# Modulation products in four column groups and in pairs, and half of a long convolution summed in a PSUM bank

## The chip, the cores and the metric

The kernel runs on one core of one Trainium2 chip, in one launch, with all inputs in float32. The metric is the device time of the whole launch in microseconds (us); the median of three executions is given. A core has TensorE (PE: matmuls, its weight loads are listed as PEld), VectorE (DVE), ScalarE (ACT), GpSimd (POOL) and SyncE (SP, which here only issues transfers), and 16 DMA engines.

## The reference

The whole computation is a chain of transformer-like blocks on 512 tokens of width 1024. The change lies in the front part of the first block alone:

```python
mod = adaln(c, w_ada[i], b_ada[i])            # silu(c) @ w_ada + b_ada: 1024 -> 6144, split in six
mod_c = adaln(c_ctx[None, :], w_ada[i], b_ada[i])
hc = modulate(rmsnorm(ctx, norm1_w[i]), mod_c[0], mod_c[1])     # h * (1 + scale) + shift
pc = hc @ w_in[i][:, :COL_Z]                  # 256 context tokens
h = modulate(rmsnorm(x, norm1_w[i]), mod[0], mod[1])
proj = h @ w_in[i]                            # 512 tokens
glu = proj[..., COL_GLU:COL_GATE]
u = glu[..., :CONV_DIM] * jax.nn.sigmoid(glu[..., CONV_DIM:])
u = dwconv(u.reshape(bsz * n_seg, seg_len, CONV_DIM), lp['conv_dw_w'], lp['conv_dw_b'])   # 31 taps
xbc = jax.nn.silu(dwconv(proj[..., COL_XBC:COL_DT], lp['ssm_conv_w'], lp['ssm_conv_b']))  # 5 taps
dt = jax.nn.softplus(proj[..., COL_DT:COL_Z] + lp['ssm_dt_bias'])
```

A state space scan, the merge, several MLPs, a second and a third block follow, each in a stage of its own. Nothing of them is changed.

## The kernel before

Channels lie on the 128 partitions in blocks (8 blocks for a width of 1024), tokens along the free dimension. `Front` is the first of the stages. Each stage ends with a barrier of all engines, and the next one's transfers are issued behind it.

**Weight products.** All large products go through `Flow`. A unit is one output block of 128 columns of a weight matrix: 512 KB of weights, loaded into one of four slots (`RING`). ScalarE rounds the weights to a high part (`split_high`), VectorE computes the low part (`split_low`), and TensorE multiplies three times (high by low, low by high, high by high) for each of 8 row blocks: 24 matmuls of 512 columns. The high parts have two buffers, so the high part of unit n + 2 can be made only when unit n is multiplied, and its low part comes after that; VectorE therefore has to serve each unit in time. The results lie in PSUM banks of a ring of five (`banks[0:5]`), and a bank is used again when ScalarE or VectorE has emptied it.

**Order of the units.** First eight pairs `gate`, `value` (the GLU), then 16 `x` units and 8 `b` units, each with a second product for the 256 context tokens (24 matmuls of 256 columns, in a bank of its own), one `dt` and 8 `c` units. The engines' queues go through this list in the same order. Between them stand the late modulation units `ada`: 8 among the `x`, 4 among the `b`, and 4 at the end of the stage.

**Modulations.** One `ada` unit computes 256 of the 6144 modulation columns. The stationary operand is a block of `cond` (128 rows; its first two columns are silu(c) and silu(c_ctx), the rest zero, 64 columns in all), the moving operand 256 columns of `w_ada` in plain float32. The eight row blocks k go alternately to the lower and the upper 64 partitions of one bank. ScalarE copies the bank out (`keep_modulation`), and two small matmuls with a chooser `sel` add up the halves and turn them into columns of `mod` (`columns`). The first eight (`first_modulation`) run before any weight product: they give shift and scale of the tokens. All eight have to be done before the tokens are scaled; ScalarE and VectorE then make high and low parts of the scaled tokens block by block, and the first `gate` unit takes them as they come.

**Long convolution.** 31 taps over segments of 64 tokens for 8 channel blocks. Blocks 0, 2, 4 and 6 are summed by GpSimd from products that ScalarE makes. Blocks 1, 3, 5, 7 are VectorE's: one instruction for a tap, `u = tap * w + u` with `u` in SBUF, four taps behind each `gate` or `value` unit, two behind each `x` or `b`, three behind an `ada`, one behind others (`long_conv`). Two blocks are summed in alternation, so that an instruction never waits for the one just before it. Each finished block of `u` is stored by SyncE after all weights of the stage are issued.

**Short convolution.** Behind each `x`, `b` and `c` unit ScalarE writes the center tap and VectorE adds four taps, which it reads from the PSUM bank (`short_conv`); the silu of a unit is ScalarE's, one unit later, and the results of the `b` and `c` units are stored in pairs by ScalarE's queue.

## Time and profile before

| | |
|---|---|
| executions | 3745.32, 3745.45, 3743.51 us; median 3745.32 |
| profiled execution | span 3744.2 us from the first to the last instruction; no time of its own is given beside the span |
| stage `Front` | from the start to about 461 us; the next stage's first instruction is at 466.9 us |
| TensorE busy over the span | 96% |
| mean granted TensorE clock | 0.983 of full |

The profile gives busy time for each engine, the waits with what released them, and a timeline. Start times in it are microseconds from the start of the span. A fraction "PEclk" is the mean granted TensorE clock over a stretch: 1.00 is 2.4 GHz, and as there are only the levels 1.2 and 2.4 GHz, 0.92 says that the lower one held for 16% of the time. Durations of instructions that follow closely overlap a little, so that the distance of two starts is the better price.

### The profile page before, as it was taken

The page shows a single profiled execution, that of the slowest core. Times are in us where ns is not written, and L with a number is a line of the kernel's source. Part 1 is how long each engine was busy: PE and PEld are TensorE (multiplying, and loading weights), DVE is VectorE, ACT ScalarE, POOL GpSimd, SP SyncE. Part 2 cuts the span into 40 slices and gives each one's busy share as a digit, 9 for nine tenths or more (in the row PEclk, how much of TensorE's full clock was granted, in tenths as well). Part 3 has the DMA queues.
Part 4 walks back from the last instruction along what each step waited for, and adds up shares of the span by engine and source line. Part 5 has one row for each costly group of instructions (what it writes and reads, how often), then busy time and mean ns, then how long its engine had stood idle before and what let it go on. Part 6 is the DMA issues. An engine that isn't in the chain of part 4 may idle for free. (4 is left out here: it accounts for less than half of the span.)

```text
span 3744.2 us, 49253 instructions
## 1 busy us (share of the span) xinstructions
PE 3592.0 (96%) x20305; PEld 2949.0 (79%) x20305; DVE 2115.6 (57%) x2807; ACT 1511.4 (40%) x2402; POOL 460.8 (12%) x379
## 2 busy tenths in 40 slices
PE   8899889989899999999989999999999999999999
PEld 6788777778688878887768778887987888776887
DVE  5999668865543454445576564444354654456743
ACT  5464377643332332222453343223352322255322
POOL 3574032300000000002112000000000000054000
PEclk9999989999999999999999999999999999999999
DMA  6234454333233333333330133333232333411332
GB/s 196 74 120 140 156 163 133 99 107 95 80 96 97 99 92 96 97 98 94 89 90 3 37 113 95 99 94 106 81 89 76 94 99 93 136 57 40 96 96 85
DMA packets 597254, 364.79 MB, mean 97 GB/s; under 512 B 16775, under 2 KB 578775, under 8 KB 596519
## 3 DMA queue, kind: packets, MB, share of 16 engines
q1 hardware_dynamic: 592439, 349.91, 31.7%
q10 hardware_dynamic: 4592, 11.73, 0.8%
q8 instruction: 161, 2.64, 0.3%
q14 instruction: 62, 0.51, 0.1%
HBM read 345.70 MB, written 15.89 MB: 97 GB/s over the span
## 5 line engine op out<-in xcount | busy, mean ns | idle before, releaser
L1220 PE MATMUL later_bank<-arena 128*128 128x512 f32 (+1 forms) x6792 | 1438.8, 373 | 19.3 <-DVE arena L1192 15.3
L1220 PEld LDWEIGHTS later_bank<-arena 128*128 128x128 f32 x6792 | 1195.7, 189 | 256.6 <-DVE arena L1192 24.7
L1184 ACT ACTIVATE arena<-arena 128x1024 fp32r<-128x1024 f32 (+2 forms) x550 | 570.4, 1037 | 1593.8 <-PE later_bank L1220 768.4
L1220 PE MATMUL middle_bank<-arena 128*128 128x512 f32 x4944 | 1141.4, 392 | 24.6 <-DVE arena L1192 16.4
L1220 PEld LDWEIGHTS middle_bank<-arena 128*128 128x128 f32 x4944 | 928.0, 188 | 239.5 <-DVE arena L1192 25.1
L1192 DVE TENSOR_TENSOR arena<-arena 128x1024 fp32r<-128x1024 f32 (+2 forms) x550 | 686.9, 1249 | 592.8 <-ACT arena L1184 590.9
L1220 PE MATMUL front_bank<-arena 128*128 128x512 f32 (+3 forms) x1776 | 355.3, 361 | 17.5 <-DVE arena L1192 13.0
L1220 PEld LDWEIGHTS front_bank<-arena 128*128 128x128 f32 (+1 forms) x1776 | 296.7, 191 | 70.6 <-DVE arena L1192 14.8
L1391 POOL TENSOR_TENSOR arena<-arena 128x512 f32<-128x512 f32 x120 | 180.7, 1506 | 141.4 <-ACT arena L1636 124.8
L1220 PE MATMUL ssd_bank<-arena 128*128 128x512 f32 x576 | 147.5, 408 | 5.2 <-DVE arena L1192 5.2
L1220 PEld LDWEIGHTS ssd_bank<-arena 128*128 128x128 f32 x576 | 109.4, 194 | 29.4 <-DVE arena L1192 5.9
L1782 DVE SCALAR_TENSOR_TENSOR arena<-arena,columns 128x512 f32<-128x512 f32 x120 | 129.3, 1132 | 4.3
L1759 DVE SCALAR_TENSOR_TENSOR arena<-front_bank,columns,arena 128x510 f32<-128x510 f32 (+1 forms) x224 | 126.4, 623 | 2.7 <-ACT arena L1567 1.7
L3002 POOL MEMSET arena<- 128x512 f32 x1 | 0.5, 527 | 982.3 <-PE middle_bank L1220 982.3
L511 ACT ACTIVATE arena<-arena 128x128 f32<-128x128 f32 x256 | 81.3, 388 | 15.4 <-DMA arena<-scratch_cum 15.2
L1636 ACT ACTIVATE arena<-arena,columns 128x512 f32<-128x512 f32 x120 | 78.5, 719 | 4.3 <-POOLq L1392 2.9
L566 DVE TENSOR_TENSOR arena<-arena 128x512 f32<-128x512 f32 x64 | 75.2, 1229 | 3.5 <-ACT arena L514 3.2
L2411 POOL TENSOR_SCALAR arena<-arena,small 128x128 f32<-128x128 f32 (+3 forms) x64 | 68.5, 1082 | 51.6 <-DVE small L2584 51.6
L2400 POOL MEMSET arena<- 16x512 f32 x1 | 0.5, 514 | 566.7 <-PE later_bank L1220 566.7
L2309 DVE TENSOR_TENSOR arena<-later_bank,arena 128x512 f32<-128x512 f32 x32 | 22.1, 692 | 78.1 <-PE later_bank L1220 78.1
L2273 ACT ACTIVATE arena<-arena 128x512 f32<-128x512 f32 x32 | 20.2, 632 | 111.7 <-DVEq L2304 111.7
L842 PEld LDWEIGHTS branch_bank<-arena 64*64 64x64 f32 x1792 | 55.4, 135 | 8.7 <-issue 7.3
(462 smaller groups left out, 3163.6 us busy)
## 6 DMA issues: line engine op xcount, KB each, us to landing
arena<-in_w_in SPq DMA_DIRECT2D x114, 512.0 KB, 3.8
arena<-in_ffn_w_gate SPq DMA_DIRECT2D x76, 512.0 KB, 3.7
arena<-in_ffn_w_up SPq DMA_DIRECT2D x76, 512.0 KB, 3.7
arena<-in_w_mlp SPq DMA_DIRECT2D x64, 512.0 KB, 3.9
arena<-in_w_ada SPq DMA_DIRECT2D x48, 512.0 KB, 5.3
arena<-in_ffn_w_down SPq DMA_DIRECT2D x48, 512.0 KB, 3.9
arena<-scratch_cum SPq DMA_DIRECT2D x64, 256.0 KB, 5.4
arena<-in_gm_w_in SPq DMA_DIRECT2D x32, 512.0 KB, 3.9
```

The lines of the kernel that those rows point to most:

```text
L511: ins = act.activation(seg[:, k, c, :], seg[:, k, c, :], ACT.Relu, scale=-1.0, bias=cum[:, c, h:h + 1])
L566: dve.tensor_tensor(mix[:, k, :, :], seg[:, k, :, :], cbm[k // R], ALU.mult).then_inc(mixes, 1)
L842: ins_ = pe.matmul(out[p, block_of(h)], left[p, h, :], right[p, h, :], start=True, stop=True)
L1184: act.activation(self.high[q % self.AHEAD][:, 0:kb * cols], self.raw[g % RING][:, 0:kb * cols], ACT.Copy).then_inc(self.high_done, 1)
L1192: dve.tensor_tensor(self.low[g % RING][:, 0:kb * cols], self.raw[g % RING][:, 0:kb * cols], self.high[q % self.AHEAD][:, 0:kb * cols].bitc ...
L1220: ins = pe.matmul(out, still, moving, start=first and n_pass == 0, stop=last and n_pass == 2)
L1391: order.then(pool.tensor_tensor(self.u[:, b, :], self.u[:, b, :], self.prod[:, m % self.PRODUCTS, :], ALU.add))
L1636: act.activation(self.prod[:, p % self.PRODUCTS, :].rearrange("p (s t) -> p s t", s=NSEG), tap, ACT.Copy, scale=column(core, "conv_dw_w", ...
L1759: ins = dve.scalar_tensor_tensor(dst, src, w, dst, ALU.mult, ALU.add)
L1782: ins = dve.scalar_tensor_tensor(out, tap, w, out, ALU.mult, ALU.add)
L2309: dve.tensor_tensor(self.whole[:, n, :], flow.bank(up, n), self.whole[:, n, :], ALU.mult).then_inc(flow.emptied["dve"], 1)
L2411: pool.tensor_scalar(buf, buf, self.rden[:, m % NJ:m % NJ + 1], None, ALU.mult).then_inc(self.normed, 1)
```

## The change

- `cond` has 32 columns instead of 64, and the four row blocks of a step go to four groups of 32 partitions of the bank. `sel` adds up four groups. This is so for all 24 modulation units.
- The first eight modulation units come in the order 0, 4, 1, 5, 2, 6, 3, 7: each pair gives shift and scale of two token blocks. Their columns go alternately to two PSUM banks. VectorE computes shift and scale pair by pair, and ScalarE and VectorE make the operands of two blocks at a time, the first two pairs ahead of the last modulations. TensorE waits for the fourth pair before the first unit. Four transfers of small parameters instead of three are issued ahead of each of the first modulations' weights.
- VectorE's four blocks of the long convolution are summed one after the other in a PSUM bank of their own (bank 4, which served as the second modulation bank before); only the last tap writes to SBUF. Each tap waits for the one before it. The order of the GLU blocks is 0 to 7, and a block's taps begin when that block is there.
- `Flow` has four banks instead of five, and the turns of the tokens use four.
- The stores of `u` are issued by SyncE behind the weights of the fourth `c` unit, ahead of the last four `c` and the last four `ada`. The silu and the store of the last `c` unit come behind the first of the last four `ada`.

```diff
-    GLU_ORDER, POOL_B, DVE_PAIRS = (0, 1, 3, 2, 5, 7, 4, 6), (0, 2, 4, 6), ((1, 3), (5, 7))
+    GLU_ORDER, POOL_B, DVE_B = (0, 1, 2, 3, 4, 5, 6, 7), (0, 2, 4, 6), (1, 3, 5, 7)
+    FIRST_ORDER = (0, 4, 1, 5, 2, 6, 3, 7)
...
-        self.ada_banks, self.mod_bank = self.banks[5:7], self.banks[7]
+        self.ada_banks, self.mod_banks = self.banks[5:7], (self.banks[7], self.banks[4])
+        self.mod_bank, self.conv_bank = self.mod_banks
...
-        self.flow = Flow(st, arena, self.RING_AT, self.banks[0:5], [j for kind, n, j in units])
+        self.flow = Flow(st, arena, self.RING_AT, self.banks[0:4], [j for kind, n, j in units])
...
-            for tile, row, count, col, ap in islice(later, 3 if n >= 2 else 0):
+            for tile, row, count, col, ap in islice(later, 4 if n >= 2 else 0):
...
-        flow.load(sp, [j for kind, n, j in self.units[2:]])
+        last = [kind for kind, n, j in self.units].index("c") + 4
+        flow.load(sp, [j for kind, n, j in self.units[2:last]])
         for b in range(DB):
...
             sp.dma_start(self.u_dram[:, b:b + 1, :], self.u[:, b:b + 1, :]).then_inc(self.u_sent, 16)
+        flow.load(sp, [j for kind, n, j in self.units[last:]])
...
-                rows = slice(64 * (k % 2), 64 * (k % 2) + 64)
-                ins = pe.matmul(self.half(i)[rows, :], self.cond[:, 4 * part + k, :], w[:, k, :], start=part == 0 and k < 2, stop=part == 1 and k >= 2)
+                ins = pe.matmul(self.half(i)[GROUP * k:GROUP * (k + 1), :], self.cond[:, 4 * part + k, :], w[:, k, :], start=part == 0, stop=part == 1)
...
+        def modulated(pair):
+            act.wait_ge(self.mod_ready, pair + 1)
+            for k in (2 * pair, 2 * pair + 1):
+                act.activation(self.high[:, k, :], self.normed[:, k, :], ACT.Identity, ...).then_inc(self.rounded, 1)
+                if k >= self.SCALED_BY_VECTOR:
+                    act.activation(self.normed[:, k, :], self.normed[:, k, :], ACT.Identity, ...).then_inc(self.whole, 1)
         for i in range(self.FIRST_ADA):
             self.keep_modulation(act, i)
+            if i in (3, 5):
+                modulated((i - 3) // 2)
         flow.split_high(act, 0)
...
+        modulated(2)
+        modulated(3)
+        flow.split_high(act, 1)
...
             if kind == "ada":
                 self.keep_modulation(act, i, j)
+                if i == self.first_tail:
+                    self.silu(act, XB + 2 * BB - 1)
...
+        modulated(0)          # VectorE: shift and scale of a pair
+        modulated(1)
+        operands(0)           # VectorE: whole and low part of the pair's two blocks
         for k in range(1, tiles):
...
+        operands(1)
+        modulated(2)
         flow.split_low(dve, 0)
+        operands(2)
+        modulated(3)
+        operands(3)
+        flow.split_low(dve, 1)
...
-                ins = dve.scalar_tensor_tensor(out, tap, w, out, ALU.mult, ALU.add)
+                order.wait(self.mark)
+                if k == CONV_K - 1:
+                    dve.scalar_tensor_tensor(by_segment(self.u[:, b, :]), tap, w, sums, ALU.mult, ALU.add).then_inc(self.v_conv, 1)
+                else:
+                    self.mark = order.tick(dve.scalar_tensor_tensor(sums, tap, w, sums, ALU.mult, ALU.add))
```

## Rows read from the trace of the kernel before

**Rows 1.** The page's first line: the span.

```profile
span 3744.2 us, 49253 instructions
```

**Rows 2.** Busy time by stretch, all engines; the first column is the stretch's length.

```profile
42.40:52.00 9.60, 9.31 (x29) 6.81 (x30) 6.97 (x11) 7.69 (x11) 0.00 (x0) 0.73 0.03 9
80.00:167.00 87.00, 76.37 (x325) 61.83 (x324) 80.27 (x76) 38.47 (x58) 50.79 (x32) 0.92 0.26 73
167.00:300.00 133.00, 130.45 (x789) 110.39 (x788) 131.09 (x166) 87.38 (x144) 97.26 (x66) 1.00 0.39 120
```

**Rows 3.** Waits of TensorE, 80 to 167 us: engine, line, released by, total, times, longest.

```profile
PE front_bank L1220 <- DVE arena L1192: 9.5, 4, 3.2
PE front_bank L1220 <- DVE arena L1714: 1.1, 1, 1.1
```

**Rows 4.** Waits of TensorE, 167 to 400 us.

```profile
PE front_bank L1220 <- DVE arena L1192: 3.5, 3, 1.5
```

**Rows 5.** Busy time of L1782 alone, the long convolution's taps, by stretch.

```profile
80.00:167.00 87.00, 49.05 (x42) 0.92 0.26 73
167.00:300.00 133.00, 51.08 (x42) 1.00 0.39 120
```

**Rows 6.** Timeline: VectorE's taps in a row (start, length, line, operation).

```profile
89.05 6.87 DVE L1782 SCALAR_TENSOR_TENSOR arena<-arena,columns 128x512 f32<-128x512 f32 x4
105.36 2.73 DVE L1782 SCALAR_TENSOR_TENSOR arena<-arena,columns 128x512 f32<-128x512 f32 x4
430.63 3.10 DVE L1759 SCALAR_TENSOR_TENSOR arena<-front_bank,columns,arena 128x510 f32<-128x510 f32 x4
```

**Rows 7.** Shortest, median and longest of the two lines, in ns.

```profile
L1782 DVE SCALAR_TENSOR_TENSOR arena<-arena,columns x120: 737/751/1850, 85.5 to 395.4; 128x512 f32<-128x512 f32 x120
L1759 DVE SCALAR_TENSOR_TENSOR arena<-front_bank,columns,arena x224: 462/733/752, 167.3 to 449.6; 128x510 f32<-128x510 f32 x56, 128x511 f32<-128x511 f32 x56
```

**Rows 8.** Timeline around one x unit, 245 to 260 us.

```profile
248.03 4.27 DVE L1759 SCALAR_TENSOR_TENSOR arena<-front_bank,columns,arena 128x510 f32<-128x510 f32 x8
252.45 3.56 DVE L1782 SCALAR_TENSOR_TENSOR arena<-arena,columns 128x512 f32<-128x512 f32 x2
255.93 2.30 DVE L1192 TENSOR_TENSOR arena<-arena 128x1024 fp32r<-128x1024 f32 x1
258.29 8.61 PE L1220 MATMUL front_bank<-arena 128*128 128x512 f32 x48 [1.50 <-DVE arena L1192]
```

**Rows 9.** Timeline: float32 matmuls in one, two and four parts of the array.

```profile
505.70 3.72 PE L480 MATMUL ssd_bank<-arena 128*128 128x256 f32 x16 [0.38 <-DVEq L583]
457.98 1.95 PE L1491 MATMUL front_bank<-arena 128*64 128x256 f32 x16
1966.55 1.16 PE L813 MATMUL branch_bank<-arena 64*64 64x64 f32 x64 [0.70 <-ACT arena L939]
```

**Rows 10.** Timeline of the start, 36 to 68 us.

```profile
36.30 1.95 PE L1474 MATMUL front_bank<-arena 128*64 128x256 f32 x16
38.18 1.22 PE L1502 MATMUL front_bank<-small,arena 128*128 128x2 f32 x8
39.88 2.93 ACT L1541 ACTIVATE arena<-arena,mod,small 128x512 fp32r<-128x512 f32 x4 [0.19 <-DVE small L1685]
42.43 7.56 PE L1220 MATMUL front_bank<-arena 128*128 128x512 f32 x21 [3.03 <-DVE arena L1694]
50.25 17.31 PE L1220 MATMUL front_bank<-arena 128*128 128x512 f32 x75 [0.26 <-DVE arena L1694]
```

**Rows 11.** Transfers of the first modulations' weights, issue to landing.

```profile
L1353 SPq DMA_DIRECT2D arena<-in_w_ada x16: 389/390/507, 1.3 to 27.0; - x16
DMA to landing us min/median/max: 4.5/5.3/9.4
```

**Rows 12.** Waits of TensorE, 445 to 470 us.

```profile
PE ssd_bank L428 <- PEq L84: 5.9, 1, 5.9
PE front_bank L1491 <- DMA arena<-in_w_ada: 2.6, 2, 2.0
```

More of the change, by code:

```diff
@@ L1361, in sync @@
             else:
-                sp.wait_ge(self.v_conv, [c for pair in self.DVE_PAIRS for c in pair].index(b) + 1)
+                sp.wait_ge(self.v_conv, self.DVE_B.index(b) + 1)
             sp.dma_start(self.u_dram[:, b:b + 1, :], self.u[:, b:b + 1, :]).then_inc(self.u_sent, 16)
+        flow.load(sp, [j for kind, n, j in self.units[last:]])
         sp.wait_ge(self.u_sent, 16 * DB)
@@ L1489, in modulation @@
             for k in range(4):
-                rows = slice(64 * (k % 2), 64 * (k % 2) + 64)
-                ins = pe.matmul(self.half(i)[rows, :], self.cond[:, 4 * part + k, :], w[:, k, :], start=part == 0 and k < 2, stop=part == 1 and k >= 2)
+                ins = pe.matmul(self.half(i)[GROUP * k:GROUP * (k + 1), :], self.cond[:, 4 * part + k, :], w[:, k, :], start=part == 0, stop=part == 1)
             ins.then_inc(flow.products, 1)
@@ L1674, in vector, with modulated, operands @@
             dve.wait_ge(self.turned, m + 1)
-            dve.tensor_copy(self.normed[:, k, :], self.banks[m % 5][:, :]).then_inc(self.taken, 1)
+            dve.tensor_copy(self.normed[:, k, :], self.banks[m % self.TURN_BANKS][:, :]).then_inc(self.taken, 1)
+        both = lambda name, k, n: column(core, name, k, n).unsqueeze(2).to_broadcast([P, n, 2])
+        by_part = lambda ap: ap.rearrange("p (s k q) -> p s k q", s=2, q=2)
+        biases = column(core, "b_ada", 0, 2 * DB).rearrange("p (s k) -> p s k", s=2)
+        mod1 = by_part(core.mod[:, 0:2 * DB, :].rearrange("p n q -> p (n q)"))
+        def modulated(pair):
+            now = slice(2 * pair, 2 * pair + 2)
+            dve.wait_ge(self.mod_done, 2 * pair + 2)
+            order.then(dve.tensor_tensor(mod1[:, :, now, :], by_part(self.mod_banks[pair % 2][:, 0:4 * DB])[:, :, now, :],
+                                         biases[:, :, now].unsqueeze(3).to_broadcast([P, 2, 2, 2]), ALU.add))
+            dve.scalar_tensor_tensor(self.scale[:, now, :], mod1[:, 1, now, :], 1.0, both("norm1_w", 2 * pair, 2), ALU.add, ALU.mult).then_inc(self.mod_ready, 1)
+            dve.wait_ge(self.mod_ready, pair + 1)
+        def operands(pair):
+            for k in (2 * pair, 2 * pair + 1):
+                dve.wait_ge(self.rounded, k + 1)
+                if k < self.SCALED_BY_VECTOR:
+                    order.then(dve.tensor_scalar(self.normed[:, k, :], self.normed[:, k, :], self.scale[:, k, 0:1], core.mod[:, k, 0:1], ALU.mult, ALU.add))
+                else:
+                    dve.wait_ge(self.whole, k - self.SCALED_BY_VECTOR + 1)
+                dve.tensor_tensor(self.low[:, k, :], self.normed[:, k, :], self.high[:, k, :].bitcast(F32), ALU.subtract).then_inc(self.ready, 1)
+        dve.wait_ge(self.taken, 1 + 2 * DB)
+        modulated(0)
+        modulated(1)
+        operands(0)
         for k in range(1, tiles):
@@ L1678, in vector @@
             dve.wait_ge(self.turned, m + 1)
[L1679 to L1696 removed]
+            dve.tensor_copy(core.columns[:, k * P:(k + 1) * P], self.banks[m % self.TURN_BANKS][:, 0:P]).then_inc(self.taken, 1)
+        operands(1)
+        modulated(2)
+        flow.split_low(dve, 0)
+        operands(2)
+        modulated(3)
+        operands(3)
+        flow.split_low(dve, 1)
         dve.wait_ge(self.padded, 3)
         taps, glus = 0, 0
[L1699 removed]
         for kind, i, j in units:
```

89 lines of the change are left out of this document (35 added, 54 removed).

## The prediction

> **What bounds the kernel now.** I read the page first: TensorE is busy for 96% of the span of 3744.2 us [rows 1], so what counts is where it waits, where its clock is low, and which of its own work can go. Everything the diff touches runs in the first 461 us, so I then asked for busy time by stretch of that stage, and for TensorE's waits in it. Four places come out.
>
> First, the GLU stretch, 80 to 167 us. TensorE is busy for 76.37 of 87 us, its granted clock is 0.92, and VectorE is busy for 80.27 us [rows 2]. TensorE's waits there are 9.5 + 1.1 = 10.6 us, all for VectorE [rows 3], nearly all for the low part of the next weights (L1192). A clock of 0.92 between 1.2 and 2.4 GHz is 0.16 of 87 us at the lower level, 14 us, in which half the work is lost: 7.0 us. The stretch so loses 17.6 us, and TensorE's own need is 87 - 17.6 = 69.4 us.
>
> Second, the x and b units. TensorE is busy for 130.45 of 133 us there, and VectorE for 131.09 [rows 2]; TensorE waits 3.5 us in all up to 400 us [rows 4]. Both are full. One x unit shows the cycle: VectorE needs 4.27 us for the short convolution, 3.56 for two taps and 2.30 for the low part, and the product starts 1.50 us late [rows 8].
>
> Third, the start: the last two of the first modulations end at 38.2, their columns at 39.4, and the first product starts at 42.43, is starved (21 matmuls in 7.56 us), and runs on from 50.25 [rows 10], with a clock of 0.73 [rows 2]. Fourth, the end: 2.6 us of waits for the last modulations' weights, and 5.9 us between the stages [rows 12].
>
> The timeline tells why VectorE is full. Four taps take 2.73 us at 105 us, but 6.87 at 89 us [rows 6]; the distance of two starts is (2.73 - 0.74) / 3 = 0.66 us in the one, and (6.87 - 1.78) / 3 = 1.70 in the other. The median is 751 ns and the longest 1850 [rows 7]. The 42 taps of the GLU stretch take 49.05 us [rows 5]: with n long ones, 0.66 (42 - n) + 1.70 n = 49.05 gives n = 20. The long ones lie where GpSimd sums its blocks (it is busy for 50.79 of the 87 us). The short convolution, of the same operation and width but with one operand in PSUM, is never longer than 752 ns in 224 instructions, GpSimd at work or not [rows 7].
>
> **The change, part by part.**
>
> *Taps in PSUM.* No VectorE instruction before has both an input and its output in PSUM. Bounds: below, the undisturbed SBUF distance of 0.66 us; above, two passes through one bank, 2 x 0.75 = 1.50. I take the nearest row, the short convolution of the c units, where each instruction waits for the one before it as the new taps do: (3.10 - 0.75) / 3 = 0.78 us [rows 6]. The new wait is thus priced in: 0.78 instead of 0.66 for an undisturbed tap, 0.78 instead of 1.70 for a disturbed one. The 42 taps of the GLU stretch fall from 49.05 to 32.8 us, and VectorE's load from 80.3 to 64.1, below TensorE's 69.4. It no longer sets the pace. Of the 17.6 us I give back 15: L1192 itself has two SBUF inputs and still doubles to 2.30 us now and then [rows 8]. In 167 to 300 us the taps fall from 51.08 [rows 5] to 32.8, VectorE from 131.1 to 112.8, and the waits of 3.5 us [rows 4] go.
>
> The Trainium skill, VectorE: DVE Perf Modes, section on the TRN2 errata, gives a PSUM source 120 fixed cycles against 58 for an SBUF one, which speaks against the move: by it each tap would cost some 0.06 us more, 2.7 us of VectorE time in the GLU stretch. The trace disagrees: 0.73 to 0.75 us with a PSUM source, 0.74 and more without [rows 7]. By the page the load would be 66.8 us, still under 69.4, and the sum perhaps 1 us smaller.
>
> *Four column groups.* 16 float32 matmuls of 256 columns take 3.72 us in the whole array and 1.95 in two halves; the 64 small ones in four quadrants take 1.16, that is 16 steps of about 0.07 us with four running in each [rows 9]. So groups do run together. Bounds: nothing gained (1.95), or half the steps. 1.95 is 7 steps of 0.216 and a last of 0.43; four groups leave 3 steps and the last, 1.08 us, a gain of 0.87. I take it. For the 12 `ada` among x and b, where TensorE is full, that is 10.4 us. The first eight are costed with the start, the last four with the end.
>
> The Trainium skill, TensorE: Matmul & The Clock Gate, Part 3, has three column tiles at 2.38 times the speed of one, not 3. At that ratio four would reach 3.17, 3.72 would become 1.17 us, and the 12 would give 9.4 instead of 10.4. The trace's own ratio for two is 1.91.
>
> *Four banks.* An x unit takes two, so unit n + 2 now waits until the short convolution of unit n has emptied its first bank. From the end of unit n: high part 1.05, low part 1.23 or 2.30, then up to 4.27, so 6.6 or 7.6 us, against the 8.61 us of unit n + 1 [rows 8]. It fits. Without the cover each of the 24 units would pay; I put 1 us for those where a long low part meets an `ada`'s three taps. For x and b together: 10.4 + 3.5 - 1 = 13 us.
>
> *The start.* The larger groups of parameters issue the middle weights later, yet as many transfers stand ahead of the last, which is issued at about 27.0 as before, and the queue then needs 4.5 to 9.4 us [rows 11]; I put its landing at 34.5. Half a modulation (0.5) and the columns (1.2, as 38.18 to 39.4 [rows 10]) lead to 36.2. Then ScalarE's queue holds: the high part of the first weights 1.05, four passes over the third pair's two blocks at 2.93 / 4 = 0.73 [rows 10], so 40.2; VectorE's last low part and the fourth pair's shift and scale, 0.8. TensorE waits for that pair and starts at 41.0 instead of 42.43, but with six blocks of eight ready. It has been idle for 4 us, longer than the 3.03 before, so its clock will drop again; with 24 matmuls partly at 0.43 us I end the first unit at 48 to 50, against 50.9 (three matmuls behind 50.25). Gain 2, from -1 to 4.
>
> *The end.* With the product steps shorter, each load of the last four `ada` is issued sooner, but they are partly bound by their landing (2.6 us of waits [rows 12]), which grows where the products shrink. Four times 0.87 is 3.5; I keep 2.8 of it, bounds 1 and 4. The eight stores of `u` stand in SyncE's queue ahead of the weights of the last four c units. They wait for taps of VectorE that by the counts end with the fifth b unit (52 by the end of the GLU, 56 in x, the rest in b); four slots of weights, 20 us of product, cover them, so nothing. If a tap were late, SyncE would hold the weights and TensorE would stand. With these stores and the last silu gone from the end, the gap of 5.9 us shrinks to a plain change of stage: 2 us, bounds 0 and 3.
>
> *Sum.* 15 + 13 + 2 + 2.8 + 2 = 34.8 us. Against the profiled span of 3744.2 that is 3709.4; the median of the executions lies 1.1 above the span (3745.3), so 3710.5, and I say 3711. The next stage begins at a low clock already; I put that at 0, within 4.
>
> **The rivals.**
>
> *Column groups overlap no better than halves.* For it: the trace has four only as quadrants of half the rows. Against it: in all of its tiled rows as many matmuls run together as there are parts. It takes away 10.4 of x and b, 1.5 of the end and 0.5 of the start: 3723.
>
> *VectorE's relief is half given back.* The chain makes each tap wait, and four banks tie TensorE to the short convolution; a lag that formerly cost nothing now costs. For it: VectorE's remaining load of 64.1 in 69.4 leaves 5 us, and 7.6 in 8.61 leaves 1. Then the GLU loses some 8 of its 15 and x and b 5 of 13: 3724.
>
> *A tap that reads and writes one bank is slow, and the kernel slower.* Place: L1782's successor. At 1.50 us the 84 taps of both stretches cost 126 us instead of 100.1 [rows 5], 26 more; VectorE is the bound there, so TensorE waits 26 us more and the `ada` gain in x and b is hidden. Start, end and gap keep 6.8. That is 3745.3 + 26 - 6.8 = 3764.5. It decides from 84 (p - 1.19) = 6.8, p = 1.27 us for a tap. Against it: 0.75 us for reads of PSUM that write SBUF [rows 7].
>
> *The change moves VectorE's time but TensorE gets nothing*, as the clock falls for other gaps: only the certain terms stay, about 3735.
>
> **How the numbers follow.** Forecast 0.66, no better overlap 0.10, relief half given back 0.14, slow taps 0.05, clock 0.05. The forecast's own range is 3700 to 3720: GLU 9 to 17.6, start -1 to 4, end and gap 1 to 7, next stage 4 either way, not all at once. With the two middle rivals the range is 3699 to 3727. 0.2%, 7.5 us, is about what separates a difference from none in a measurement of this kernel. Only the slow taps lie beyond it on the other side: faster 0.93, same 0.02, slower 0.05.
>
> **What the profile will show.** Taps of 0.73 to 0.75 us with none above 0.8, at distances of 0.78; VectorE under 68 us in the GLU stretch and TensorE's waits for L1192 under 3 us; modulation groups of 16 at about 1.08 us, with starts in fours; the first product at about 41 us; the stage's end some 33 us earlier. I am wrong if taps last over 1 us, if matmuls still start in twos, or if new waits for emptied banks appear at the x units.

## The result, and the profile after

The changed kernel takes 3728.55 us (median of 4 runs, 3725.46 to 3730.49), the kernel before 3745.39 (4 runs, 3743.51 to 3748.58): ratio 0.9952, 95% interval 0.9941 to 0.9964. It is faster by 16.8 us. The forecast was 34.8 us faster, 3711, with a range of 3699 to 3727. The sign was right and the size was twice what came. The profiled execution has 3730.49 us of its own and a span of 3728.4.

The page and the views that answer to the rows of before: first the page's first line and its row of the taps (in section 5: instructions, busy us and mean ns, idle before).

```profile
span 3728.4 us, 49265 instructions
...
L1819 DVE SCALAR_TENSOR_TENSOR front_bank<-arena,columns,front_bank 128x512 f32<-128x512 f32 x116 | 87.6, 755 | 7.2 <-DVE arena L1790 0.7
```

Busy time by stretch, columns as in [rows 2]: the GLU stretch, which now ends near 155, and x and b behind it.

```profile
80.00:155.00 75.00, 73.02 (x337) 60.76 (x336) 65.75 (x79) 40.18 (x60) 52.59 (x34) 0.98 0.32 85
155.00:290.00 135.00, 128.99 (x805) 109.14 (x804) 114.38 (x176) 89.01 (x149) 88.57 (x68) 1.00 0.39 121
```

The taps have 755 ns each, and none is long ([rows 7] had up to 1850). TensorE is busy for 73.02 of 75 us in the GLU stretch at a clock of 0.98, where it was 76.37 of 87 at 0.92. In x and b VectorE is no longer full (114 of 135, before 131 of 133), yet TensorE is busy for less of it than before, 128.99 of 135 against 130.45 of 133. Its waits from 155 to 400 us say why; L1790 is the short convolution, which empties the banks of an x or b unit.

```profile
PE front_bank L1220 <- DVE arena L1790: 9.7, 14, 1.0
```

The waits from 425 to 450 us answer to [rows 12].

```profile
PE front_bank L1498 <- DMA arena<-in_w_ada: 5.4, 3, 2.0
PE ssd_bank L428 <- PEq L84: 1.7, 1, 1.7
```

And the start, which answers to [rows 10]: rows of TensorE, ScalarE and VectorE around the last of the first modulations, some left out, then the first product. L1700 and L1702 make the fourth pair's shift and scale.

```profile
35.80 1.94 PE L1482 MATMUL front_bank<-arena 128*32 128x256 f32 x16
37.66 1.01 PE L1512 MATMUL front_bank<-small,arena 128*128 128x2 f32 x4
38.61 1.93 PE L1482 MATMUL front_bank<-arena 128*32 128x256 f32 x16
40.47 1.87 PE L1512 MATMUL front_bank<-small,arena 128*128 128x2 f32 x8
40.95 1.05 ACT L1184 ACTIVATE arena<-arena 128x1024 fp32r<-128x1024 f32 x1
...
44.91 0.69 DVE L1712 TENSOR_TENSOR arena<-arena 128x512 fp32r<-128x512 f32 x1 [0.72 <-ACT arena L1551]
45.52 0.16 DVE L1700 TENSOR_TENSOR mod<-front_bank,columns 128x8 f32<-128x8 f32 x1
...
45.98 6.37 PE L1220 MATMUL front_bank<-arena 128*128 128x512 f32 x21 [3.64 <-DVE small L1702]
```

Where the time went shows best in points that both traces have. The kernels of the experiments are in the same table. "Unit 1" is the start of the second x unit's context half, "ada" the start of the first and of the twelfth modulation among x and b, "tail" that of the first of those at the end, "next" the next stage's first matmul (us from the span's start).

| kernel | first product | unit 1 | ada 1 | ada 12 | tail | next |
|---|---|---|---|---|---|---|
| before | 42.43 | 166.44 | 169.41 | 384.72 | 446.36 | 466.99 |
| changed | 45.98 | 154.06 | 157.02 | 370.34 | 431.72 | 448.97 |
| groups_only | 42.21 | 168.98 | 171.94 | 389.08 | 449.88 | 469.81 |
| four_banks_only | 43.11 | 167.79 | 170.75 | 392.89 | 454.53 | 474.10 |
| psum_taps_only | 42.73 | 152.59 | 155.55 | 368.48 | 430.12 | 449.46 |
| centre_first | 44.25 | 153.14 | 156.10 | 357.17 | 420.78 | 438.64 |
| centre_act_only | 46.47 | 155.57 | 158.53 | 368.66 | 431.04 | 448.63 |
| centre_dve_only | 43.98 | 152.91 | 155.87 | 385.59 | 454.40 | 472.38 |
| start_early | 40.74 | 148.95 | 151.91 | 365.31 | 426.63 | 444.00 |
| both | 40.28 | 148.26 | 151.22 | 352.29 | 417.48 | 434.55 |
| centre_old_start | 40.59 | 150.47 | 153.43 | 354.50 | 418.05 | 436.06 |
| warm | 40.70 | 147.07 | 150.03 | 351.11 | 414.70 | 431.42 |

The front stage ends 18.0 us earlier than before. By parts: the start loses 3.5, from there to unit 1 it gains 124.0 - 108.1 = 15.9, the eleven pairs of x and b units from the first to the twelfth modulation gain 215.3 - 213.3 = 2.0, the c units 0.3, the tail from its first modulation to its last columns (14.7 us before, 15.6 now) loses 0.9, and the gap to the next stage gains 4.2. Of the 18.0 us the profiled executions differ by 15.8 at the end. A difference of 1 or 2 us comes up in the later stages, which are the same in all kernels: centre_first is 28.4 us ahead of before at "next" and 29.5 at the last matmul.

Each row of the table is one execution, and the start scatters most. The changed kernel, centre_first, centre_act_only and centre_dve_only have the same start, yet their first product comes between 43.98 and 46.48 and their unit 1 between 152.91 and 155.57. A difference of 2 us at the start is therefore not a result by itself.

So one part of the change, x and b, came to 2 us of a forecast 13. The forecast had 34.8 us at this point, so 16.8 are missing: 11 of them here, 5.5 at the start, 3.7 in the tail, less 3.4 that the GLU stretch, the gap and the c units gave more.

### The profile page after: what moved, and what is told of

Same layout as the page of the kernel before. It is cut to its first block and busy times, and to the rows that moved or that the text cites. A ratio compares the mean times of both kernels' runs of the same rounds, so it can differ in the third digit from the quotient of the medians.

```text
span 3728.4 us, 49265 instructions
## 1 busy us (share of the span) xinstructions
PE 3577.1 (96%) x20305; PEld 2936.6 (79%) x20305; DVE 2073.9 (56%) x2813; ACT 1510.1 (41%) x2402; POOL 445.4 (12%) x379
## 5 line engine op out<-in xcount | busy, mean ns | idle before, releaser
L1220 PE MATMUL later_bank<-arena 128*128 128x512 f32 (+1 forms) x6792 | 1439.2, 373 | 19.3 <-DVE arena L1192 15.1
L1220 PE MATMUL middle_bank<-arena 128*128 128x512 f32 x4944 | 1142.5, 392 | 23.1 <-DVE arena L1192 14.7
L1399 POOL TENSOR_TENSOR arena<-arena 128x512 f32<-128x512 f32 x120 | 165.5, 1379 | 140.8 <-ACT arena L1652 124.3
L1790 DVE SCALAR_TENSOR_TENSOR arena<-front_bank,columns,arena 128x510 f32<-128x510 f32 (+1 forms) x224 | 126.5, 626 | 2.7 <-ACT arena L1584 1.7
L1819 DVE SCALAR_TENSOR_TENSOR front_bank<-arena,columns,front_bank 128x512 f32<-128x512 f32 x116 | 87.6, 755 | 7.2 <-DVE arena L1790 0.7
L511 ACT ACTIVATE arena<-arena 128x128 f32<-128x128 f32 x256 | 81.3, 388 | 16.6 <-DMA arena<-scratch_cum 16.4
```

Source lines behind the costliest of these rows:

```text
L511: ins = act.activation(seg[:, k, c, :], seg[:, k, c, :], ACT.Relu, scale=-1.0, bias=cum[:, c, h:h + 1])
L1220: ins = pe.matmul(out, still, moving, start=first and n_pass == 0, stop=last and n_pass == 2)
L1399: order.then(pool.tensor_tensor(self.u[:, b, :], self.u[:, b, :], self.prod[:, m % self.PRODUCTS, :], ALU.add))
L1790: ins = dve.scalar_tensor_tensor(dst, src, w, dst, ALU.mult, ALU.add)
L1819: self.mark = order.tick(dve.scalar_tensor_tensor(sums, tap, w, sums, ALU.mult, ALU.add))
```

## The experiments

All times are medians, with the ratio to the kernel before, run on the same chip beside them, and its 95% interval. Where two experiments are compared, the ratios are the safer measure, as not all of them ran on the same chip. Edits are shown against the kernel that is named.

### One part of the change at a time

groups_only, the kernel before with four column groups of 32:

```diff
-                rows = slice(64 * (k % 2), 64 * (k % 2) + 64)
-                ins = pe.matmul(self.half(i)[rows, :], ..., start=part == 0 and k < 2, stop=part == 1 and k >= 2)
+                ins = pe.matmul(self.half(i)[GROUP * k:GROUP * (k + 1), :], ..., start=part == 0, stop=part == 1)
```

> The kernel before with four column groups of 32 in all 24 modulations and nothing else changed. Theory A (in the x and b units of the kernel before VectorE is full, 131 of 133 us, so a modulation that is shorter there mostly turns into waits of TensorE for VectorE; the changed kernel lost its gain in x and b to waits for emptied banks): groups of 16 at 1.07 us, but only some 3 us of the 12 times 0.87 come through, time about 3740. Rival (TensorE alone sets the pace in x and b, and the groups pay in full wherever they stand): 10.4 + 2 or more, time about 3732.

3743.52 us, ratio 0.9993 (0.9984 to 1.0001). That can't be told from no change, and lies nearer to the 3740 of theory A than to the rival's 3732. The profiled execution was the slowest of its 11 (3749.62), so its table row is no measure of the whole, but it shows where the saving went. TensorE's waits between the first and the twelfth modulation were 3.5 us in the kernel before [rows 4] and are now:

```profile
PE front_bank L1220 <- DVE arena L1192: 8.3, 3, 3.5
```

The eleven modulations in this stretch save 9.7 us, but the stretch grows from 215.3 to 217.1. Waits for VectorE take 4.8 us more. The rest lies in the granted clock, which is 0.96 over this stretch where the kernel before has 1.00; it is low in the three places where one of the waits stands (0.91 from 190 to 210 us, 0.83 from 250 to 270 and from 310 to 330). First groups_only, then the kernel before:

```profile
171.94:389.08 217.14, 208.81 (x1273) 177.54 (x1273) 206.31 (x277) 120.44 (x201) 116.82 (x88) 0.96 0.40 125
169.41:384.72 215.31, 211.76 (x1274) 179.42 (x1273) 205.14 (x277) 120.52 (x201) 120.12 (x88) 1.00 0.40 126
```

As this execution is the slowest of the 11, the size is not typical; that the saving did not come through is what the times say too.

four_banks_only, the kernel before with one flow bank less:

```diff
-        self.flow = Flow(st, arena, self.RING_AT, self.banks[0:5], ...)
+        self.flow = Flow(st, arena, self.RING_AT, self.banks[0:4], ...)
```

> The kernel before with four flow banks for five and nothing else changed; taps stay in SBUF. Theory A (a unit's first bank is released too late, because the centre tap and with it the short convolution stand behind the high part of weights whose transfer has not landed): new waits of TensorE for L1759 (the short convolution) of 0.7 us and more per pair of x and b units, some 8 to 12 us, time about 3755. Rival (the fifth bank is hardly used, my prediction's term of 1 us): time 3746.

3751.23 us, ratio 1.0013 (1.0004 to 1.0022), 4.9 us slower. The waits of the same stretch:

```profile
PE front_bank L1220 <- DVE arena L1759: 6.9, 8, 2.1
```

From ada 1 to ada 12 it needs 222.1 us, 6.8 more than before: 3.4 us are waits, the rest TensorE's own work, which takes longer at a granted clock of 0.99 for 1.00. The fifth bank was worth several us, not the one that I had put on it, though less than theory A said.

psum_taps_only, the kernel before with the new long_conv, its bank and the new block order:

```diff
+        self.conv_bank = self.banks[4]
-        self.flow = Flow(..., self.banks[0:5], ...)
+        self.flow = Flow(..., self.banks[0:4], ...)
```

> The kernel before with VectorE's half of the long convolution summed in a PSUM bank (so four flow banks) in the new block order; modulations, start and end as before. Theory A: the GLU stretch gains its 15 to 16 us, x and b pay about 8 us for banks less the 3.5 us of waits that were there, time about 3734. Rival (the banks cost nothing and what is missing in the changed kernel is at its start and in its modulations): 15 + 3.5 gained, time about 3727.

3730.89 us, ratio 0.9953 (0.9940 to 0.9965). This part alone is as fast as the whole change (0.9952). In the table it has reached "next" at 449.46, the changed kernel at 448.97: groups, pairing and the new tail together gave 0.5 us. The time lies between theory A's 3734 and the rival's 3727, and in one point theory A missed: from ada 1 to ada 12 it waits for banks hardly at all.

```profile
PE front_bank L1220 <- DVE arena L1759: 0.5, 2, 0.3
```

With modulations in two halves the four banks cost 0.5 us; with modulations in four groups the same four banks cost 9.4 (9.7 up to 400 us). Both kernels take the same time over this stretch, 212.9 and 213.3 us. Something other than TensorE's own work sets the length.

### What holds the banks

The trace of the changed kernel shows it around one pair of x units (rows of the timeline, some left out). Call the unit that ends at 176.6 U.

```profile
176.63 1.07 PE L1498 MATMUL front_bank<-arena 128*32 128x256 f32 x16
176.73 0.37 SPq L1174 DMA_DIRECT2D arena<-in_w_in  x1
...
178.10 8.58 PE L1220 MATMUL front_bank<-arena 128*128 128x512 f32 x48
...
181.16 1.06 ACT L1184 ACTIVATE arena<-arena 128x1024 fp32r<-128x1024 f32 x1 [3.80 <-DMA arena<-in_w_in]
182.12 0.76 ACT L1584 ACTIVATE arena<-front_bank,columns 128x512 f32<-128x512 f32 x1
182.25 1.23 DVE L1192 TENSOR_TENSOR arena<-arena 128x1024 fp32r<-128x1024 f32 x1 [2.62 <-ACT arena L1184]
...
183.39 4.27 DVE L1790 SCALAR_TENSOR_TENSOR arena<-front_bank,columns,arena 128x510 f32<-128x510 f32 x8
...
187.42 8.60 PE L1220 MATMUL front_bank<-arena 128*128 128x512 f32 x48 [0.74 <-DVE arena L1790]
```

At 176.73, when U's slot in the weights' ring is free, SyncE issues the weights of U+2. (The ring has four slots, and the modulation between the units takes two of them, so that U+2 uses U's.) They land 4.4 us later, at 181.16, and ScalarE's high part of them is first in its order: the centre tap of U (L1584), whose product had been there since 176.6, comes behind it at 182.12. VectorE's low part follows at 182.25, and U's short convolution at 183.39. It empties U's first bank just before its end, and only then does U+2 start, at 187.42. From U's end that is 10.8 us. What covers it is the modulation and its columns, 1.47 us from 176.63 to 178.10, and U+1 with 8.43 us (half of a pair in centre_first below, less the modulation): 9.9 us. The rest, 0.9, is lost in each pair (the row has 0.74 of it as a wait). With a modulation of 1.95 us for 1.07 the cover is 10.8, and nothing is lost, as psum_taps_only shows. The loop of 10.8 and U+2's own 8.5 is 19.3 us per pair, whatever the modulation costs: the 0.88 us that the groups save go into the wait. (Measured from ada 1 to ada 12, a pair is 213.3 / 11 = 19.4 us.)

centre_first breaks the loop by order alone, and makes nothing smaller:

```diff
 # ScalarE, unit loop of the changed kernel
-            flow.split_high(act, j.split0 + 2)
+            if kind not in ("x", "b", "c"):
+                flow.split_high(act, j.split0 + 2)
...
                                bias=column(core, "ssm_conv_b", n)).then_inc(self.centered_c, 1)
+                flow.split_high(act, j.split0 + 2)
 # VectorE, unit loop
-            if kind != "ada":
+            if kind not in ("x", "b", "c", "ada"):
                 flow.split_low(dve, j.split0 + 2)
...
                 self.short_conv(dve, i + {"x": 0, "b": XB, "c": XB + BB}[kind], j)
+                flow.split_low(dve, j.split0 + 2)
```

> The changed kernel, but in the x, b and c units ScalarE takes the centre tap before the high part of the unit after next's weights, and VectorE makes the short convolution before the low part of them. Theory A: the short convolution no longer waits for the landing of weights, the banks come free some 4 us earlier, the 9 us of waits for L1790 fall under 1 us, time about 3720. Rival (the short convolution is late because VectorE is busy with taps, or TensorE only moves the wait to the low part of the weights, L1192): no gain, 3727 to 3730.

3717.08 us, ratio 0.9922 (0.9908 to 0.9935); the interval lies clear below that of the changed kernel. TensorE has no wait at all between ada 1 and ada 12, and the pair takes 18.32 us. The same place in its timeline:

```profile
175.27 0.76 ACT L1585 ACTIVATE arena<-front_bank,columns 128x512 f32<-128x512 f32 x1
175.44 16.92 PE L1220 MATMUL front_bank<-arena 128*128 128x512 f32 x96
...
176.07 4.28 DVE L1793 SCALAR_TENSOR_TENSOR arena<-front_bank,columns,arena 128x510 f32<-128x510 f32 x8 [1.21 <-ACT arena L1585]
...
178.04 1.06 ACT L1184 ACTIVATE arena<-arena 128x1024 fp32r<-128x1024 f32 x1 [1.55 <-DMA arena<-in_w_in]
```

The modulation ended at 175.0, the short convolution runs from 176.07 to 180.35, and the weights land meanwhile. The two products after it run as one row of 96 matmuls. From ada 1 to ada 12 it is 201.1 us, 12.3 less than in the changed kernel and 14.2 less than before: this is the 13 us of the forecast. The order is not free everywhere. From ada 12 to the tail, where the c units have no modulation between them and ScalarE waits for no landing, the stretch grows from 61.4 us to 63.6, nearly all of it one wait for the low part that the changed kernel does not have there:

```profile
PE front_bank L1220 <- DVE arena L1192: 2.7, 2, 2.4
```

A kernel with the new order in the x and b units alone was not run.

The two orders apart. centre_act_only has only ScalarE's half of the edit:

> The changed kernel with only ScalarE's order altered: the centre tap of x, b and c units before the high part of the unit after next's weights; VectorE still makes the low part of those weights before the short convolution. Theory A (what holds the bank is the landing of the weights, which reaches the short convolution through whatever stands ahead of it on either engine): VectorE's low part still waits for the landing, so the waits of some 9 us for L1790 stay and the time stays near 3728. Rival (the late centre tap itself, or ScalarE's load, was the cause): waits under 2 us and the time of centre_first, 3717.

3728.05 us, ratio 0.9955 (0.9943 to 0.9968): nothing gained by the whole time, as theory A has it. Most of the waits stay:

```profile
PE front_bank L1220 <- DVE arena L1792: 5.9, 10, 1.1
```

They are 5.9 us where the changed kernel has 9.4, and ada 1 to ada 12 takes 210.1 us, 3.2 less. So ScalarE's order alone gives about a quarter of the 12.3 us in this stretch; the c units behind it take 1.0 us more in this trace, and in the time nothing is seen of it.

centre_dve_only has only VectorE's half:

> The changed kernel with only VectorE's order altered: the short convolution ahead of the low part; ScalarE still makes the high part of the next weights ahead of the centre tap. Theory A: the centre tap still waits for the landing, so the waits for L1790 and the pair of units at 19.2 to 19.3 us stay and the time is that of the changed kernel, 3728; only both orders together open the loop. Rival (the low part's own 1.2 us on VectorE was the cause): half of the gain or more, 3722 or less.

3750.68 us, ratio 1.0016 (1.0007 to 1.0025), 22 us slower than the changed kernel. Neither expectation had that. One pair shows it:

```profile
195.50 1.06 ACT L1184 ACTIVATE arena<-arena 128x1024 fp32r<-128x1024 f32 x1 [6.70 <-DMA arena<-in_w_in]
196.46 0.76 ACT L1584 ACTIVATE arena<-front_bank,columns 128x512 f32<-128x512 f32 x1
...
197.26 4.28 DVE L1791 SCALAR_TENSOR_TENSOR arena<-front_bank,columns,arena 128x510 f32<-128x510 f32 x8 [3.38 <-ACT arena L1584]
...
201.68 1.22 DVE L1192 TENSOR_TENSOR arena<-arena 128x1024 fp32r<-128x1024 f32 x1
...
202.96 8.61 PE L1220 MATMUL front_bank<-arena 128*128 128x512 f32 x48 [1.45 <-DVE arena L1192]
```

The centre tap still waits for the landing, the short convolution for the centre tap, and now the low part of the landed weights, which the next product needs, waits for the short convolution too. Landing, high part, centre tap, 4.28 us of short convolution and low part stand in one line, and the pair takes 20.9 us, (385.59 - 155.87) / 11; in centre_first it is 201.1 / 11 = 18.3. Over the eleven pairs that is 16.4 us more than in the changed kernel; 7.4 more are lost in the stretch of the c units, from ada 12 to the tail (68.8 us for 61.4). I had seen that the landing reaches the short convolution, and not that it would then reach the product by the longer way. That it is the landing that starts this line, and that both engines' orders must change, is shown the more clearly.

### The start

start_early takes TensorE's wait for the fourth pair away by making that pair's shift and scale earlier:

```diff
 # TensorE, ahead of the unit loop
-        pe.wait_ge(self.mod_ready, DB // 2)
 # VectorE
-        operands(2)
         modulated(3)
+        operands(2)
```

> The changed kernel; TensorE does not wait for the fourth pair's shift and scale ahead of the first product, and VectorE makes that pair's shift and scale before the operands of the third pair. Theory A (two things delay the first product: this wait, 3.6 us, and a low clock from 35 us on that an order of work does not mend): first product near 43.5 in place of 45.98, yet it starves behind the scaled blocks, and it starts at a low clock; context of the first x unit 1 to 2 us earlier, time 3727. Rival (the wait is the whole loss of the start): 3.6 us gained, 3725.

3724.01 us, ratio 0.9946 (0.9933 to 0.9958). In the trace the first product starts at 40.74 in place of 45.98, and unit 1 is 5.1 us earlier. That is more than either theory gave. The medians say 4.5, the ratios 2, with intervals that overlap.

both is centre_first with this edit:

> centre_first and start_early together. Theory A: they lie in different stretches and add, 3717 less 1 to 2: 3715.5. Rival (an earlier first product runs at the low clock and starves, nothing is kept): 3717.

3717.03 us, ratio 0.9924 (0.9910 to 0.9937), the time of centre_first. By the table it is 4.1 us ahead at "next", but its profiled execution is the fastest of five (3710.64; the others lie between 3714.55 and 3719.77). Whether the earlier start keeps anything on top of centre_first these runs don't settle.

centre_old_start is centre_first with the start of the kernel before, groups kept, pairing gone:

> centre_first with the start of the kernel before (all first eight modulations ahead of one shift and scale, parameters in groups of three, five banks for turns), but with four column groups in it: the pairing alone undone. Theory A (the pairing costs more than it gives, since ScalarE's passes between the modulations hold TensorE back and its clock falls for longer): first product near 42, first x unit's context near 141.5 against 143.2, time 3715. Rival (the pairing gains its forecast 2 us, and the late first product is made up for by blocks that are ready): context near 145, time 3719.

3713.32 us, ratio 0.9916 (0.9902 to 0.9929). Against centre_first the first product comes 3.7 us earlier, unit 1 2.7 us earlier. In the traces the pairing as it was written costs these 2.7 us; the intervals of the two times overlap. The groups by themselves are no sure gain at the start: this kernel's first product comes at 40.59, but that of groups_only at 42.21, and the kernel before has 42.43.

The clock has its part. Between 20 and 46 us the granted clock is 0.90 in the kernel before, 0.66 in the changed kernel, 0.87 in both. It falls in two places. One is around the first product; every kernel but warm and best has it. The other comes with the column groups, at 20 to 30 us. Behind the second of the first modulations TensorE makes the columns of the first, which need ScalarE's copy of its bank. In the kernels with two groups TensorE does not wait for that copy. With four it is done sooner and stands idle. Here is this wait in groups_only, then the stretch in groups_only and in the kernel before:

```profile
19.43 0.61 PE L1503 MATMUL front_bank<-small,arena 128*128 128x2 f32 x4 [1.95 <-ACT arena L1513]
```

```profile
20.00:30.00 10.00, 10.00 (x63) 7.51 (x63) 4.86 (x8) 0.77 (x2) 0.00 (x0) 0.50 1.00 339
20.00:30.00 10.00, 10.00 (x88) 7.42 (x84) 6.70 (x11) 0.77 (x2) 0.00 (x0) 1.00 1.02 347
```

In the eight kernels with four groups in which this wait took 1.05 to 1.95 us, the clock from 20 to 30 us is 0.50 to 0.66; in start_early, both and warm, where it took 0.58 to 1.01, it is 1.00, as in the three kernels with two groups. So part of what the groups save at the start goes into the clock: the second turn of the tokens, right behind, takes 5.73 us in the changed kernel and 3.87 in both.

Later in the changed kernel a modulation takes 1.94 us at 35.80 where it took 1.07 at 31.37, which is the lower of the two levels; TensorE had stood 0.95 us ahead of 33.39 and 0.69 us ahead of 35.18. The run warm fills the waits of the second half of the start in the kernel of both:

```diff
 # first_modulation, ahead of its matmuls
+        for _ in range(8 if i >= 4 else 0):
+            pe.transpose(self.half(i)[:, 0:P], self.core.ident[:], self.core.ident[:])
 # ahead of the first product
+        for _ in range(16):
+            pe.transpose(self.half(0)[:, 0:P], core.ident[:], core.ident[:])
```

> The kernel of run both with TensorE kept at work in the waits of its start: eight transposes of the identity into the modulation's own bank ahead of each of the first eight's last four modulations, and sixteen ahead of the first product (they are overwritten; no result uses them). Theory (the low clock around the first product, 39.5 to 46.3 us in that run, follows TensorE's idle times): the granted clock of the stretch 20 to 46 rises from 0.87 to near 1, the first unit ends 2 to 3 us earlier, 3715. Rival (the clock falls whatever TensorE does, or the transposes themselves delay the modulations): no gain or 1 us lost, 3717 to 3718.

The stretch from 20 to 46 us in both, then in warm (columns as in [rows 2]):

```profile
20.00:46.00 26.00, 21.16 (x177) 14.38 (x178) 18.57 (x40) 12.75 (x20) 0.00 (x0) 0.87 0.93 299
```

```profile
20.00:46.00 26.00, 25.59 (x233) 18.91 (x233) 18.18 (x40) 12.65 (x20) 0.00 (x0) 1.00 0.92 300
```

The clock stays at its upper level, and unit 1 comes at 147.07 against 148.26. The time is 3714.89 us, ratio 0.9918 (0.9905 to 0.9932): 2.1 us by the medians, within the intervals. best (below) has the same transposes, and its clock from 20 to 46 us is 0.87 all the same, since it was low ahead of the first of them. Behind that point the two agree. From 29.8 to 60 us, first both, then warm, then best:

```profile
29.80:60.00 30.20, 25.88 (x137) 19.71 (x138) 16.22 (x30) 18.21 (x28) 0.00 (x0) 0.89 0.65 205
29.80:60.00 30.20, 29.35 (x188) 22.39 (x186) 16.84 (x32) 19.23 (x30) 0.00 (x0) 1.00 0.65 202
29.80:60.00 30.20, 29.45 (x209) 22.51 (x208) 18.25 (x37) 18.37 (x27) 0.00 (x0) 1.00 0.63 198
```

That the low clock around the first product went with idle time of TensorE is shown in these two kernels; that filling the idle time is worth anything for the whole kernel is not.

### The end

tail_two moves two of the last four modulations of both among the b units:

```diff
-            units += [("b", n, ...)] + (next_ada() if n % 2 else [])
+            units += [("b", n, ...)] + (next_ada() if n % 2 or n in (2, 4) else [])
```

> The kernel of run both with two of the last four modulations placed behind the third and fifth b units; two stay at the end. Theory (the last four stand on their own and each takes 3.5 to 4 us, for the landing of its weights, not for its products, so column groups give nothing there; among the b units the same weights land behind other work): the stage's tail from the first late modulation to the next stage's first product falls from 17.1 to about 10, each of the two costs 1.5 us among the b units, 3713. Rival (more weights in the ring delay the b units' own, or the next stage waits for the last c unit's stores instead): no gain, 3717.

3710.03 us, ratio 0.9905 (0.9892 to 0.9919), 7 us less than both by the medians and by the ratios, though the ends of the intervals overlap. In its trace the first tail modulation starts at 420.30 and the next stage at 429.15: 8.9 us, against 17.1 in both. The two that were moved add 3.3 us (8.6 us of a b unit and 1.4 for the modulation make steps of 9.98 without a wait):

```profile
298.72 1.07 PE L1497 MATMUL front_bank<-arena 128*32 128x256 f32 x16
299.72 0.61 PE L1511 MATMUL front_bank<-small,arena 128*128 128x2 f32 x4
300.19 8.58 PE L1220 MATMUL front_bank<-arena 128*128 128x512 f32 x48
308.70 1.07 PE L1497 MATMUL front_bank<-arena 128*32 128x256 f32 x16
```

best is tail_two and warm together:

> tail_two and warm together: the changed kernel with the centre tap and the short convolution first, the first product not waiting for the fourth pair, TensorE kept at work in the waits of the start, and two of the last four modulations among the b units. If the gains are separate stretches and add, 3710 less the 2 us of warm: 3708, below both kernels of the study. Rival (the earlier start is given back in the later stages through the clock, as the gain of run warm in its first stage was partly): 3710.

3711.14 us, ratio 0.9901 (0.9884 to 0.9917). It can't be told from tail_two, and its first product came at 43.36 where warm had 40.70, behind a clock of 0.66 from 20 to 30 us. The two are the fastest of the study, 0.95% and 0.99% under the kernel before, and 17 to 19 us under the changed one.

## Why the prediction was wrong, step by step

**Taps in PSUM: right.** Forecast 0.73 to 0.75 us with none above 0.8, and distances of 0.78; measured 742 to 757 ns for 116 taps, with a median of 756, at distances of 0.79 (three taps in 2.34 us at 189.44). VectorE's load in the GLU stretch was to fall below 68 of 87 us and is 65.75 of 75. The forecast gave this stretch a gain of 15 us; the trace has 15.9 from the first product to unit 1, or 14.2 from the end of the first unit, where the forecast's term for the start ends. The rival of a slow tap in one bank did not come, and the clock in this stretch is 0.98, so the rival that the clock takes everything did not come here either; its 3735 had no sum behind it.

**Four column groups: the duration right, its worth in x and b wrong.** 16 matmuls take 1.07 us (forecast 1.08). Against one part of the array [rows 9] that is 3.72 / 1.07 = 3.48 times the speed; by an estimate from the ratio that the Trainium skill has for three column tiles (TensorE: Matmul & The Clock Gate, Part 3) they would have taken 1.17, and the trace disagrees. The rival of groups that overlap no better than halves did not come. But where I wrote "for the 12 `ada` among x and b, where TensorE is full, that is 10.4 us", TensorE was full only by a little. In the kernel before, VectorE was as full, and groups_only gained nothing clear of noise. In the changed kernel the loop of the banks was 19.3 us, TensorE's own pair 19.2 with the old modulations and 18.3 with the new. A saving counts up to the next limit, and this limit was already reached.

**Four banks: this step failed.** "An x unit takes two, so unit n + 2 now waits until the short convolution of unit n has emptied its first bank" was the right dependency. The sum behind it was not: "high part 1.05, low part 1.23 or 2.30, then up to 4.27, so 6.6 or 7.6 us, against the 8.61 us". It leaves out that the high part waits for the landing of its weights, 4.4 us behind U's end, and that the centre tap stands behind the high part. With it the line is 10.8 us, and the cover 9.9. I put 1 us; the waits measure 9.4, and centre_first, without them, is some 11 us faster than the changed kernel. One of the three signs that I had named against myself, "if new waits for emptied banks appear at the x units", is what happened. My middle rival, VectorE's relief half given back, was right that four banks tie TensorE to the short convolution, but it put 5 us on x and b, where 11 were missing, and took 8 from the GLU stretch, which lost nearly nothing. It argued from VectorE's load, and VectorE is idle for 20 of 135 us there. That its 3724 lies nearer is in good part luck.

**The start: wrong, 3.5 lost for 2 gained.** The forecast counts to the end of the first unit; there the loss is 1.8 us, 53.0 against 51.2, and the scatter of the start is as large. The wait behind it is plain all the same. Two terms failed. I had the last modulation's columns done at 36.2; they ended at 42.3, since much of TensorE's part of the start ran at the low clock (5.73 us for a turn of tokens that had taken 3.69, 1.94 for a modulation) and ScalarE's passes stood between the modulations. And I let VectorE make the fourth pair's shift and scale within 0.8 us of the third pair's; it made them at 45.52, behind the operands of the third pair, which wait for four of ScalarE's passes. start_early takes only this out and starts at 40.74. Whether pairing without that wait is a gain stays open: without pairing centre_old_start starts at 40.59, both with it at 40.28, and their times have overlapping intervals.

**The end: wrong in sign, small.** I kept 2.8 of 3.5 us; the tail grew by 0.9. I had said that the landing "grows where the products shrink", and it took all of it: waits for weights 5.4 us, before 2.6, and a clock of 0.68 from the first of these modulations to the next stage, where the kernel before has 0.84. tail_two shows that the place of these modulations, not their products, is what costs.

**The gap: right in kind.** It shrank from 5.9 to 1.7 us, 4.2 for my 2, beyond the bound of 3. The stores of `u` ahead of the last c units' weights held nothing up: the c stretch gained 0.3 us.

Sum of the steps by the table: 15.9 + 2.0 + 0.3 - 3.5 - 0.9 + 4.2 = 18.0, against 15 + 13 + 2 + 2.8 + 2 = 34.8. The taps and the GLU stretch held, and the gap in its kind; x and b, the start and the tail failed.

## What to carry to other kernels

Before a saving is booked on the engine that is full, add up the other loops through the same units: from a unit's end through the transfer that its slot releases, everything that stands ahead of the releasing work in each engine's order, and back to the bank. A saving gives only what the full engine's own time has over the next loop; here that was nothing, 19.2 us against a loop of 19.3. Where a second engine is as full, as VectorE in the kernel before, the same holds for it.

In an engine's program, work that frees a buffer belongs ahead of work that waits for a transfer, on every engine of the chain; done on one of two engines it gave nothing in time, or cost 22 us, and on both it gave 11. Where no transfer is waited for, as in the c units here, the new order gave nothing and took 2.2 us more.

A run of small jobs with a transfer each at a stage's end costs the landings and not the products: spread them under longer work.

## What the runs showed of the hardware

A VectorE instruction with an input and its output in the same PSUM bank ran in 742 to 757 ns for 512 float32 columns, close to an undisturbed one that had its operands in SBUF (median 751, shortest 737). GpSimd at work (52.59 of 75 us in the GLU stretch) did not lengthen one of 116. The same taps with input and output in SBUF went up to 1850 [rows 7]: in the kernel before, the 54 that lay for over 30% of their time beside an addition of GpSimd had a median of 1774 ns, the 60 beside none one of 745 and none above 881.

Four column groups of 32 ran 16 float32 matmuls of 256 columns in 1.07 us at full clock and 1.94 at the lower level.

Idle time of about 1 to 2 us in a row of small matmuls came with a fall of the granted clock to its lower level in eight kernels (1.05 to 1.95 us idle, clock 0.50 to 0.66 from 20 to 30 us), and without one in three others (0.58 to 1.01 us idle, clock 1.00). One execution of each was profiled, and no experiment changed the idle time alone.

Transposes of no use, put where TensorE waited, went with a granted clock of 1.00 from 29.8 to 60 us in both kernels that have them, where the run both had 0.89 and the changed kernel 0.77 without.
